# Depthwise convolution of a decoder layer: diagonal matrices for 128 channels, or blocks of four time phases by 32 channels

**Profile.** One profiled execution on the slowest core, in us unless ns is written; L12 is line 12 of the kernel. 1 busy time (PEld: TensorE's weight loads), 2 busy tenths in 40 slices (PEclk: granted clock), 3 DMA queues, 4 the chain that ended last, 5 costly groups with the idle time before them and its releaser, 6 DMA issues.

```text
span 2211.9 us, 34269 instructions; the slowest of 8 cores (2203.4 to 2211.9 us)
## 1 busy us (share of the span) xinstructions
PE 2018.0 (91%) x14196; PEld 1183.1 (53%) x14196; DVE 888.6 (40%) x1606; ACT 420.7 (19%) x749; POOL 91.2 (4%) x171
## 2 busy tenths in 40 slices
PE   1249999888889999999999999999999999999997
PEld 1225566656655666664445666544666654566543
DVE  1453989567646212125882111243111124211178
ACT  1211000345535111111563000000000000000012
POOL 0001000000000000000000000000000000000000
PEclk9989999989999999999999999999999999999999
DMA  9995843869942447339335655343485323544422
GB/s 178 205 192 83 143 84 58 136 106 167 171 80 58 74 81 132 58 63 223 134 129 108 127 136 131 77 76 60 75 138 97 73 48 68 91 82 77 86 105 114
DMA packets 36264, 238.96 MB, mean 108 GB/s; under 512 B 4904, under 2 KB 7464, under 8 KB 8496
## 3 DMA queue, kind: packets, MB, share of 16 engines
q0 software_dynamic: 24944, 171.60, 45.7%
q1 hardware_dynamic: 11168, 65.17, 9.2%
HBM read 388.02 MB, written 25.70 MB: 187 GB/s over the span
## 4 chain that ended last, share of the span: by engine, by line
PE 74%; DVE 12%; DMA 9%; issue 4%; ACT 2%; DVEq 0%; POOL 0%; ACTq 0%; SPq 0%; POOLq 0%
PE quad L558 56%; PE quad L645 7%; PE quad L742 3%; DMA ring<-wa 3%; PE quad L825 2%; DMA xs<-xin 2%; DVE tW L1332 1%; DMA modD<-rowq 1%; PE quad L568 1%; DVE XR L1450 1%; DMA woR<-wo 1%; PE quad L610 1%; DVE tmp L1441 1%; ACT mergedT L1027 1%; DMA bias<-lngb 1%
## 5 line engine op out<-in xcount | busy, mean ns | idle before, releaser
L558 PE MATMUL quad<-mergedT,ring 128*128 128x384 bf16 x4224 | 689.2, 327 | 7.4 <-ACT mergedT L1027 6.0
L558 PEld LDWEIGHTS quad<-mergedT,ring 128*128 128x128 bf16 x4224 | 413.6, 98 | 282.3 <-issue 10.0
L558 PE MATMUL quad<-uT,ring 128*128 128x384 bf16 x1536 | 254.2, 328 | 0.0
L558 PE MATMUL quad<-ring,hT 128*128 128x512 bf16 x1152 | 249.0, 379 | 0.0
L558 PEld LDWEIGHTS quad<-uT,ring 128*128 128x128 bf16 x1536 | 151.0, 98 | 101.0 <-issue 2.5
L645 PE MATMUL quad<-uT,ring 128*128 128x384 bf16 (+2 forms) x1152 | 192.2, 330 | 0.0
L558 PEld LDWEIGHTS quad<-ring,hT 128*128 128x128 bf16 x1152 | 112.7, 98 | 135.7
L1411 DVE TENSOR_TENSOR hT<-quad,tA 128x384 bf16<-128x384 f32 x66 | 36.8, 558 | 306.3 <-PE quad L558 299.6
L1411 DVE TENSOR_TENSOR hT<-quad,tB 128x384 bf16<-128x384 f32 x66 | 36.8, 557 | 298.1 <-PE quad L558 298.1
L645 PEld LDWEIGHTS quad<-uT,ring 128*128 128x128 bf16 x1152 | 112.7, 98 | 79.1
L568 PE MATMUL quad<-csT,ring 128*128 128x17 bf16 x1536 | 46.6, 172 | 117.6 <-ACT uT L912 74.8
(11 more groups left out here) (193 smaller groups left out, 1892.8 us busy)
## 6 DMA issues: line engine op xcount, KB each, us to landing
ring<-w POOLq DMA_DIRECT2D x75, 1024.0 KB, 10.7
ring<-wa POOLq DMA_DIRECT2D x48, 1024.0 KB, 16.5
ring<-wgt POOLq DMA_DIRECT2D x16, 1024.0 KB, 10.8
xs<-xin SPq DMA_DIRECT2D x10, 1024.0 KB, 15.4
XS<-xin SPq DMA_DIRECT2D x9, 1024.0 KB, 5.1
x1D<-XS SPq DMA_DIRECT2D x9, 1024.0 KB, 4.1
XR<-x1D SPq DMA_DIRECT2D x9, 1024.0 KB, 7.3
ring<-wbr POOLq DMA_DIRECT2D x8, 1024.0 KB, 9.5
```

Of the source, the lines that this page charges most:

```text
L558: ins = e.matmul(out, lhsT=lhsT, rhs=rhs, start=(i == 0), stop=(i == len(pairs) - 1))
```

**Timings so far.**

- measured, median of three: 2215.43 us
- the profiled execution, span of its slowest core (core 7): 2211.9 us
- busy: TensorE, VectorE, ScalarE, GpSimd: 2018.0, 888.6, 420.7, 91.2 us
- 385 to 410 us: TensorE busy, granted clock, DMA share: 21.23 us of 25, 0.86, 0.81
- 410 to 500 us: 74.71 us of 90, 0.91, 0.67
- 500 to 633 us: 112.74 us of 133, 0.98, 0.98
- 633 to 700 us: 65.74 us of 67, 0.97, 0.30
- 200 to 350 us, in steps of 50: 50.00 us of 50 each, 1.00, 1.04, 0.61 and 0.40

**Task.**

```python
def causal_depthwise(x_ext, w, b):
    out = lax.conv_general_dilated(x_ext, w[:, None, :], window_strides=(1,), padding='VALID',
                                   dimension_numbers=('NWC', 'WIO', 'NWC'), feature_group_count=x_ext.shape[-1])
    return out + b
...
    mod = jnp.dot(jax.nn.silu(c), w_ada) + b_ada           # six parts: sh1, sc1, g1, sh2, sc2, g2
    u = layer_norm(x) * (1 + sc1) + sh1
    q, k, v, glu_a, glu_b, gate_a, gate_b = jnp.split(jnp.dot(u, w_in), SPLITS, axis=-1)
    attn, k_state, v_state = attend(rope(q), rope(k), v, sinks)      # window of 128 keys
    glu = glu_a * jax.nn.sigmoid(glu_b)                    # 1024 channels
    conv_in = jnp.concatenate([conv_prev, glu], axis=1)
    conv = jax.nn.silu(layer_norm(causal_depthwise(conv_in, w_dw, b_dw), cn_gain, cn_bias))   # 31 taps
    merged = jax.nn.sigmoid(gate_a) * jnp.dot(attn, w_br_attn) + jax.nn.sigmoid(gate_b) * jnp.dot(conv, w_br_conv)
    x = layer_norm(ALPHA * x + g1 * jnp.dot(merged, w_out), ln1_gain, ln1_bias)
    u2 = layer_norm(x) * (1 + sc2) + sh2
    h = jax.nn.silu(jnp.dot(u2, w_ffn_gate)) * jnp.dot(u2, w_ffn_up)
    x = layer_norm(ALPHA * x + g2 * jnp.dot(h, w_ffn_down), ln2_gain, ln2_bias)
```

**Change tried.** The 1,024 channels are split into 32 groups of 32, and the positions into four phases (position mod 4), so that a tile has 4 phases x 32 channels on its 128 partitions and 288 columns for the 1,152 positions. A step of four positions is one 128x128 block matrix with 16 diagonals of 32; nine of them cover the 31 taps. The positions of each tile of 128 are loaded in the order of their phases; the masks, the rotary tables and the outputs follow. GLU results are copied into phase tiles by VectorE, and 16 transfers for each channel block bring them from channels to phases (`XP`); 32 transfers bring the normalised result back (`CB` to `convT`). The block matrices are built by GpSimd into three buffers. TensorE does all 32 groups: 14 among the projections, 18 in the attention; v now stands before k. VectorE's taps fall away. 16 of the modulation blocks and four rows move from the attention in between the gates and branches (`BEHIND`).

```diff
 
-CORD = (2, 3, 4, 5, 6, 7)
+NG = 32
+CONV_GLU = {("glu", 4): (0, 1), ("glu", 5): (2, 3), ("glu", 6): (4, 5), ("glu", 7): (6, 7), "k": (8,), "v": (9,),
+            ("q", 0): (10,), ("q", 1): (11,), ("q", 2): (12,), ("q", 3): (13,)}
+
+
+def adaln(vs, bs):
+
+    out = []
+    for b in bs:
+        for v in vs:
+            out.append(("ada", v, b))
+            if v in (2, 5) and b > 2 and b % 2 == 1:
+                out.append(("row", v, b // 2 - 1))
+    return out
 
 
 def pieces():
...
+    late = adaln((2,), range(8)) + [("ada", 3, 0), ("row", 2, 3), ("ada", 4, 0)] + adaln((3, 4), range(1, 4))
+    conv = [("conv", g) for g in range(14, NG)]
+    steps = []
     nl, nc = len(late), len(conv)
+    for n in range(4):
+        steps.append(late[nl * n // 36:nl * (n + 1) // 36])
     for n in range(32):
-        steps.append(conv[nc * n // 32:nc * (n + 1) // 32] + late[nl * n // 32:nl * (n + 1) // 32])
-    for k in range(6):
-        steps[2 + k].append(("sq", k // 3, k % 3, 3))
...
+BEHIND = adaln((3, 4), range(4, 8)) + adaln((5,), range(8)) + [("row", 5, 3)]
...
@@ -87,6 +86,8 @@
         out.append(("br", j))
         if j + 3 < 16:
             out.append(("gate", j + 3))
+        if j < 15:
+            out += BEHIND[len(BEHIND) * j // 15:len(BEHIND) * (j + 1) // 15]
     return out
 
 
...
-        wdwT = small("wdwT", [128, 8, 31])
-        cvT = small("cvT", [128, 8, 3])
+        wt = small("wt", [128, NG, 36], BF16)
+        ids = small("ids", [128, 32], BF16)
+        cvT = small("cvT", [128, NG, 3])
...
-        gluT = place("gluT", [128, 8, 1056], BF16, GLU)
-        gs = place("gs", [128, 8, 608], BF16, GS)
+        XP = place("XP", [128, NG, 424], BF16, GLU)
+        glS = [place("glS0", [128, 4, 296], BF16, QO + 14848), place("glS1", [128, 4, 296], BF16, KO)]
-        diag = place("diag", [128, 31, 128], BF16, DG)
+        blk = [place(f"blk{i}", [128, 36, 32], BF16, DG + 2304 * i) for i in range(3)]
-        Y = place("Y", [128, 8, 3, 384], F32, YO)
-        convT = place("convT", [128, 8, 1152], BF16, GLU)
+        Y = place("Y", [128, NG, 288], F32, YO)
+        convT = place("convT", [128, 8, 4, 288], BF16, GLU)
+        CB = place("CB", [128, NG, 288], BF16, LATE)
...
+            def block(g):
+
+                if g >= 3:
+                    pool.wait_ge(pe_done, ("conv", g - 3))
+                blk_done.up(e.tensor_tensor(out=blk[g % 3][:], in0=ids[:].unsqueeze(1).to_broadcast([128, 36, 32]),
+                                            in1=wt[:, g, :].unsqueeze(2).to_broadcast([128, 36, 32]), op=ALU.mult), ("blk", g))
+
             ident_in.up(e.dma_start(out=identb[:], in_=identd), "ident")
+            wt_in.up(e.dma_start(out=wt[:], in_=wdwd.rearrange("p (g w) -> p g w", w=36)))
+            wt_in.up(e.dma_start(out=ids[:], in_=idsd), "all")
             for key in ORDER:
                 if key == ("wo", 6):
...
+                if key == ("glu", 2):
+                    pool.wait_ge(wt_in, "all")
+                    pool.wait_ge(act_done, "silu")
+                    for g in range(3):
+                        block(g)
+                for g in range(NG - 3):
+                    if BEHIND_SLOT[g] + NRING == SLOT[key]:
+                        block(g + 3)
...
-                gf_out[i8 % 2].up(e.dma_start(out=cnew[i8], in_=gf[i8 % 2][:, 226:384]), i8)
+                if i8 >= 2:
+                    sp.wait_ge(xp_in[i8 % 2], i8 - 2)
+                for q in range(4):
+                    for h in range(4):
+                        xp_in[i8 % 2].up(e.dma_start(out=XP[32 * q:32 * q + 32, 4 * i8 + h, 128:424], in_=glS[i8 % 2][32 * h:32 * h + 32, q, :]), i8)
+                gf_out[i8 % 2].up(e.dma_start(out=cnew[i8], in_=gf[i8 % 2][:, 128:384]), i8)
...
+            rows_out(0)
+            for b in range(2):
+                sp.wait_ge(act_done, ("silu", 16 * b + 15))
+                for q in range(4):
+                    for h in range(4):
+                        cb_out.up(e.dma_start(out=convT[32 * h:32 * h + 32, 4 * b:4 * b + 4, q, :],
+                                              in_=CB[32 * q:32 * q + 32, 16 * b:16 * b + 16, :].rearrange("p (i h) n -> p i h n", h=4)[:, :, h, :]), "all")
+            rows_out(1)
...
+            def conv(g, among=ALL):
+                u = ("conv", g)
+                p = ps[take(u, among)]
+                pe.wait_ge(state_in, "all")
+                pe.wait_ge(xp_in[g // 4 % 2], g // 4)
+                pe.wait_ge(blk_done, ("blk", g))
+                for m in range(9):
+                    lhsT = blk[g % 3][:, 4 * m:4 * m + 4, :]
+                    e.matmul(p[:, 0:256], lhsT=lhsT, rhs=XP[:, g, 160 + m:416 + m], start=(m == 0), stop=(m == 8), skip_group_check=True)
+                    ins = e.matmul(p[:, 256:288], lhsT=lhsT, rhs=XP[:, g, 16 * m:16 * m + 32], start=False, stop=(m == 8), skip_group_check=True)
+                pe_done.up(ins, u)
+
+            def convs(at):
+                for g in CONV_GLU.get(at, ()):
+                    conv(g)
+
...
-            def conv(i8, c, h):
-                u = ("conv", i8, c)
-                if h == 0:
-                    p = ps[take(u, (6, 7))]
-                else:
-                    p = ps[bank[u]]
-                pe.wait_ge(dve_done, ("diag", i8, h // 2))
-                npc = 384 if c < 2 else 256
-                c0 = CH[c][0] - 126
-                for w in range(8 * h, min(31, 8 * h + 8)):
-                    ins = e.matmul(p[:, 0:npc], lhsT=diag[:, w, :], rhs=gluT[:, i8, c0 + w:c0 + w + npc], start=(w == 0), stop=(w == 30),
-                                   skip_group_check=True)
-                    if c == 2:
-                        ins = e.matmul(p[:, 256:384], lhsT=diag[:, w, :], rhs=gs[:, i8, w * 16:w * 16 + 128], start=False, stop=(w == 30),
-                                       skip_group_check=True)
-                pe_done.up(ins, (*u, h))
...
+            for kind, j, *b in gate_order():
+                if kind == "ada":
+                    ada_cols(j, *b, ALL)
+                elif kind == "row":
+                    gate_row(j, *b, ALL)
+                elif kind == "gate":
...
-                        for w, src in ((0, qT), (1, convT)):
-                            if w == 1:
-                                pe.wait_ge(act_done, ("convT", c, 7))
-                            u = ("br", j, c, w)
-                            group(ps[take(u)][:, 0:384], [(r[:, j % 2, w * 8 + kc, :], src[:, kc, c * 384:(c + 1) * 384]) for kc in range(8)], u)
+                        u = ("br", j, c, 0)
+                        group(ps[take(u)][:, 0:384], [(r[:, j % 2, kc, :], qT[:, kc, c * 384:(c + 1) * 384]) for kc in range(8)], u)
+                        pe.wait_ge(cb_out, "all")
+                        u = ("br", j, c, 1)
+                        group(ps[take(u)][:, 0:384].rearrange("p (t q r) -> p t q r", t=3, q=4),
+                              [(r[:, j % 2, 8 + kc, :], convT[:, kc, :, c * 96:(c + 1) * 96].rearrange("p q (t r) -> p t q r", t=3)) for kc in range(8)], u)
                     release("brw", j // 2)
                     pe_done.note(("br", j))
...
+            def conv(g):
+                p = psum(("conv", g))
+                act.wait_ge(const_in, "all")
+                act.go(e.activation(out=Y[:, g, :], in_=p[:, 0:288], func=AF.Identity, bias=cvT[:, g, 0:1], scale=1.0), ("free", ("conv", g)))
+                if g >= 2:
+                    act.wait_ge(dve_done, ("sum", g - 2))
+                act.step(e.activation(out=sq[g % 2][:], in_=Y[:, g, :], func=AF.Square), ("sq", g))
...
+                    if j < 2:
+                        for g in range(16 * j, 16 * j + 16):
+                            act.wait_ge(dve_done, ("cnorm", g // 4))
+                            act.go(e.activation(out=CB[:, g, :], in_=Y[:, g, :], func=AF.Silu, bias=cvT[:, g, 2:3], scale=cvT[:, g, 1:2]), ("silu", g))
...
+                s, pv, gv = glS[i8 % 2], p[:], sgt[k % 2][:]
...
+                    dve.step(e.tensor_copy(out=s[:, :, 232:296].rearrange("p q (t r) -> p t q r", t=2),
+                                           in_=gf[i8 % 2][:, 0:256].rearrange("p (t q r) -> p t q r", t=2, q=4)))
+                    dve.go(e.tensor_copy(out=s[:, :, 0:32], in_=gf[i8 % 2][:, 256:384].rearrange("p (q r) -> p q r", q=4)), ("gf", i8))
...
+            def sums(g):
+                dve.wait_ge(act_done, ("sq", g))
+                if g == 0:
+                    dve.go(e.tensor_copy(out=ysum[:], in_=Y[:, g, :]))
+                    dve.go(e.tensor_copy(out=ysq[:], in_=sq[g % 2][:]), ("sum", g))
+                else:
+                    dve.step(e.tensor_tensor(out=ysum[:], in0=ysum[:], in1=Y[:, g, :], op=ALU.add))
+                    dve.go(e.tensor_tensor(out=ysq[:], in0=ysq[:], in1=sq[g % 2][:], op=ALU.add), ("sum", g))
...
-            def diagonal(i8, h):
-                lo, hi = (0, 16) if h == 0 else (16, 31)
-                at = CORD.index(i8)
```

(176 more changed lines are left out.)

191 lines of the change are left out of this document (76 added, 115 removed).

**Outcome.** Change in run time: +4.2%.

The changed kernel takes 2308.11 us (median of four runs, 2307.4 the fastest), the kernel before 2215.78 us beside it: a ratio of 1.0415 (95% interval 1.0397 to 1.0432), 92 us slower. The profiled execution spans 2307.0 us, 95.1 more than before.

A forecast was written before the change was run, and what follows sets the result against it. The prediction took the chain between two units to bind the attention; 2215 - 58 + 18 + 17 + 3 + 10 = 2205 us, and a few us of exchange waits gone gave 2202, range 2184 to 2221 eight times in ten.

The forecast's parts named there:

- the terms of my sum: Whole kernel: 2215 - 58 attention + 18 projections + 17 gates + 3 start + 10 wait = 2205 us.
- The step that failed: Gates: 16 modulation blocks (0.81 us each) and four rows arrive from the attention, costing 17 us there.
- such waits as gone from the attention: Attention: waits for exchanges, such as modulation rows' writes (17 us in one place before), go, saving a few us.
- Attention, 190 us forecast: Attention: 4.9 us for each of 32 prompt units, 8 for four sample units; 190 us against 248, gain 58.
- The chain of 4.46 us: Attention: maximum, exponentials, next scores, next maximum between two units bind at 4.46 us, taken as 4.9 with pieces in between.
- about 91 us of convolution down to 22: Attention, TensorE: old convolution takes about 91 us; of the new form's 40 us, 22 stay there.
- 18 us of convolution and 3 at the start: Projections gain 14 convolution groups, 18 us; the larger tap table ahead of the weights costs about 3 us.
- The wait for the turned convolution: Gates: normalised result lands about 45 us after gate 0, gates 1 and 2 give TensorE 31; wait about 10 us.
- The way to the other side: Attention units take 5.7 us instead of 4.9, plus doubled wait before the branches: 2232 us; slower had chance 0.18.

The follow-up runs named there:

- the four other runs of the phase form: Changed kernel with modulation back in the attention (1.0168), branch weights in their own buffer (1.0310), moved blocks in their own buffer (1.0237), or idle attention products (1.0590).

**Why the prediction was wrong.**

The forecast was 2202 us, 13 less than before; measured were 2308, 92 more. The main cause is the move of 16 modulation blocks from the attention in between the gates. With the blocks put back in the attention, the stage of gates and branches takes 395.9 us instead of 481.7, and the kernel is 55 us faster than the changed one; with the move alone made on the kernel before, the stage grows from 383.7 to 469.0 us. Both say 85 to 86 us, where I had put 17. Set against the terms of my sum, the gates and branches cost 98 us more where I had 27, the attention gained 34 where I had 58, and the part before it cost 33 where I had 21.

Point by point:

- The step that failed: 16 blocks of modulation and four rows leave the attention for the gates, at 17 us. I counted TensorE's products (0.8 us a block) and not what a block does to the ring of four weight buffers that feeds it. Each block is 1 MB and takes one of four slots and one turn in a fixed order, but buys only 0.8 us of work in place of the gate's 15.6. A block of branch weights keeps its slot through two branch products and the gate between them, and the load that needs this slot came due in the very moment of its release: TensorE waited 47.2 us for weights, at most 11.2 us at once. With 14 of the 16 blocks loaded into a buffer of their own, spread evenly over the gates, and the other two left in the attention, no product waited for the ring; the waits for weights were 30.2 us, two waits for that buffer itself, and the kernel took 39 us less than the changed one. So the order and the slots bound the ring, and not the rate of the transfers; order and number of slots weren't separated.
- The last row's write, 15 us with VectorE behind it, moved into the last branch product and cost 13.3 us of TensorE. I had booked such waits as gone from the attention and didn't ask where they go. With the last two rows set apart, in the same run with a buffer for the blocks, 1.7 us were left.
- Attention, 190 us forecast: measured 208.0, a gain of 34 instead of 58 (5.5 of the 58 were never in it, as I counted it from 385 us and its first score product comes at 390.5). The chain of 4.46 us from one unit's maximum to the next was read in a stretch at full clock.
- What the blocks did for the attention: with all 32 in it the phase form takes 242.3 us there, no less than before (242.5). Row writes (36.8 us) and one late block (22.7 us) stand on the chain there, at a DMA share of 0.91 in the prompt units. The TensorE work that the phases save in that stage, about 91 us of convolution down to 22 by the forecast, is thus worth nothing there by itself. The move is what buys the 34 us, and pays 86 for them.
- The projections, 18 us of convolution and 3 at the start: 19 to 22 us in the four other runs of the phase form, whose projections are unchanged. The profiled core of the changed kernel has 33, with a wait of 7.6 us for VectorE, which had itself waited for the exchange of phases; the eight cores of that execution differ by 15 us here.
- The wait for the turned convolution (the normalised result, brought back from phases to channels by 32 transfers), predicted at 10 us: 13.4 us, and 14.6 to 19.0 in the other runs. The order of the terms was right: 16 VectorE passes of 1.37 us, ScalarE's activations, 16 issues of about 0.6 us. The working was loose: 16 passes at three times 0.56 us are 27 us and not 22, which the shorter measured pass made good by luck, and 45 less 31 is 14, not 10.
- The way to the other side that I named, units of 5.7 us and loads behind GpSimd's builds, isn't the one that came: units took 5.2 us, and TensorE waited for no build directly. Its own figures, 32 times 0.8 us and another 10, give 2238 us and not 2232.

The two parts don't add up exactly: the phase form alone costs 37 us, the move alone 72, together they would be 109, measured are 92. One reason is that the move gains more in the attention when the convolution there is short (34 us against 12).

What stays open: how much of the attention's 18 missing us the clock costs, and how much the held additions.

**What to carry to other kernels.**

A piece of work that is moved takes its transfers along. Before moving it, write down the order of the loads beside the order of use, with the slot that each load waits for, and check that between a release and the use of the load behind it there is at least a landing time of work (here 10 to 20 us, and 31.8 where several loads stood close together). A block held for long, with short ones after it, can leave a ring no look-ahead even though the other slots are empty. And a chain read at full clock need not hold once the engine has less to do: read the granted clock again in the stage that is left.

**What the runs showed of the hardware.**

- An addition on VectorE with two SBUF operands, 0.458 us alone, takes up to 1.43 us when it meets GpSimd's multiplication of two SBUF operands (2.11 us), and the addition behind it, 0.451 us alone, up to 2.37; each held one ends 0.3 us after the multiplication. The Trainium skill, "SBUF — State Buffer", section "SBUF: two separate sides", says that such an operation and one of GpSimd that reads SBUF exclude each other for the whole instruction; the trace agrees. In the attention TensorE waited 0.7 to 1.6 us for VectorE behind each of seven held additions.
- With TensorE 73% busy in the prompt units (121.7 of 167 us) the granted clock was 0.81; with idle products added, 74% (153.0 of 206 us), it stayed at 0.81. Before the change it was 0.96 at 84% (154.5 of 183 us). Products take longer at the lower clock, so the busy share is itself a result of it.
- After a wait of 11.2 us the gate's 96 products took 17.05 us instead of 15.6: part of them ran at the lower clock level. Seven of the eight waits in this stage had such a tail of 1.3 to 2.6 us; the eighth, of 0.8 us, had none.
